# The feed-forward loop of a two-layer trunk: where the value tile's convolution taps stand in VectorE's order

## The chip, the cores and the metric

One core of one Trainium2 chip runs the whole trunk as one program. TensorE multiplies, VectorE, ScalarE and GpSimd work on tiles, SyncE issues loads. The metric is the device time of one execution in microseconds (us); lower is better.

## The reference

The input is 1024 tokens of width 1024 in float32, batch 1, two layers. Each layer has an attention part (not touched here) and this channel mixer, with D_FF = 2816 and a causal convolution of width 3 over the tokens:

```python
def conv_ffn(h, w_up, conv_w, conv_b, w_down):
    u = h @ w_up
    u = lax.conv_general_dilated(
        u, conv_w[:, None, :].astype(u.dtype), window_strides=(1,),
        padding=[(CONV_WIDTH - 1, 0)], dimension_numbers=('NWC', 'WIO', 'NWC'),
        feature_group_count=u.shape[-1]) + conv_b
    gate, val = jnp.split(u, 2, axis=-1)
    return (jax.nn.silu(gate) * val) @ w_down
...
    h = rmsnorm(x, g_ffn_pre[layer])
    f = conv_ffn(h, ffn_w_up[layer], ffn_conv_w[layer], ffn_conv_b[layer], ffn_w_down[layer])
    x = x + rmsnorm(f, g_ffn_post[layer])
```

## The kernel before, in words

Activations lie transposed: channels on the 128 partitions, 1024 tokens along the row. The 2816 hidden channels of a layer are 22 units n of 128 (HT). A unit has a gate tile and a value tile, both 128 x 1024, and each is made by multiplying the layer's input with a block of up weights. Every float32 operand is split into a top part (fp32r) and a rest, so that a product is three matmuls: top by top, top by rest, rest by top.

Units 0 and 1 (n < PLAIN) are multiplied plainly, in four parts g0, g1, v0, v1. Units 2 to 21 use a Strassen-like scheme with seven products, P1 to P7, of 12 matmuls each (4 blocks of k, 3 matmuls each, 512 columns). Its weight combinations S1 to S4 are made on GpSimd (`sums`, `last_sum`), its token combinations T1 to T4 once per layer on VectorE (`sums_of`, then `sum_rests`, with ScalarE's `sum_tops` between them). VectorE adds the products into the tiles cx (`result`, seven additions U2, C11, W, C22, U3, C21, C12; two buffers of cx by n % 2); ScalarE's `bank_copy` starts them from P1.

Then comes the convolution: ScalarE's `tap(n, v)` writes one tap with the bias into cy (v = 0 is gate, 1 is value), and VectorE's `conv_tile(n, v)` adds the other two with two multiply-adds (lines 1802 and 1805). ScalarE applies Silu to the gate tile, VectorE multiplies the two tiles (`product`, line 1811), ScalarE copies the top part (line 1432), and VectorE subtracts it to get the rest (`hid_tail`, line 1815, which raises `hid_lo`).

The hidden tile is multiplied with the down weights into eight output tiles f = 0 to 7 (`down`, lines 1127 to 1129, 6 matmuls each), into two pairs of PSUM banks by turns. VectorE adds each to the accumulator a (`add`, line 1825). `down(n, f)` waits for the add of tile f - 2, and at f = 0 and f = 4 also for its weights (items d1 and d2) and for `hid_lo`.

Weights come as loads of 512 KB that SyncE issues. GpSimd splits each half (512 columns) into a ring of five slots, an item being a cast (line 782) and a subtraction (line 784), in an order written out by hand. An item waits until the last matmul that reads the slot's former content. `plan_ring` works the slots out from the order of TensorE's steps.

The order on TensorE in the repeating step n (n = 3 to 20) is P1 P6 P2 P5 P7, then the down tile f = 0 of unit n - 1, P4, f = 1, P3, and f = 2 to 7. On VectorE it is:

```python
result(n, "U2")
product(n - 1)
result(n, "C11")
hid_tail(n - 1)
for name in ("W", "C22", "U3"):
    result(n, name)
add(n - 1, 0); result(n, "C21"); add(n - 1, 1)
conv_tile(n, 1)
add(n - 1, 2); result(n, "C12")
for f in range(3, KT):
    add(n - 1, f)
conv_tile(n, 0)
```

GpSimd's order in that step is G1, S2, G2, S1, S3, d1 (of unit n - 1), V2, S4, d2, with the sums of a unit ahead of its G1. In the last unit (n = 21) all seven products precede the eight down tiles of unit 20, whose additions follow the loop.

Of the kernel before, what the change touches and what calls it, by code (L numbers as in the profile page):

```python
# [28 lines left out]
D = 1024  # L29
KT = D // P  # L30
# [4 lines left out]
HT = DFF // P  # L35
# [32 lines left out]
PLAIN = 2  # L68
# [3 lines left out]

def steps_of(n):

    tiles = [("dn", f) for f in range(KT)]
    if n == HT:
        return tiles
    if n == 0:
        return [("up", c) for c in PARTS]
    if n < PLAIN:  # L80
        return [("up", c) for c in ("g0", "g1", "v0", "v1")] + tiles
    ups = [("up", c) for c in PRODUCTS]
    if n == HT - 1:
        return ups + tiles
    return ups[:5] + tiles[:1] + ups[5:6] + tiles[1:2] + ups[6:] + tiles[2:]


def items_of(n):

    if n == HT:  # L90
        return ["d1", "d2"]
    if n < PLAIN:
        return ["G1", "G2", "V1", "V2"] + (["d1", "d2"] if n else [])
    if n == HT - 1:
        return ["G1", "S2", "G2", "S1", "S3", "V2", "S4", "d1", "d2"]
    return ["G1", "S2", "G2", "S1", "S3", "d1", "V2", "S4", "d2"]


def last_use(n, name):

    if name[0] == "d":
        return ("dn", 3 if name == "d1" else KT - 1)
    if n < PLAIN:
        return ("up", name[0].lower() + "1")
    return ("up", [c for c in PRODUCTS if WEIGHT_OF[c] == name][0])


def plan_ring():

    when = {}  # L110
    for n in range(HT + 1):
        for st in steps_of(n):
            when[n, st] = len(when)
    free = {r: (-1 if r < RING - 1 else -2, None) for r in range(RING)}
    slot, after = {}, {}
    for n in range(HT + 1):
        for name in items_of(n):
            r = min(free, key=lambda q: (free[q][0], q))
            slot[n, name], after[n, name] = r, free[r][1]
            use = last_use(n, name)  # L120
            free[r] = (when[n, use], (n, use))
    return slot, after


RING_SLOT, FREE_AFTER = plan_ring()
N_ITEMS = sum(len(items_of(n)) for n in range(HT + 1))
N_UPS = sum(st[0] == "up" for n in range(HT) for st in steps_of(n))


def item_count(layer, n, name):  # L130

    return N_ITEMS * layer + sum(len(items_of(m_)) for m_ in range(n)) + items_of(n).index(name) + 1

# [199 lines left out]
def trunk(nc, xT, W, small, conv, lam_in, cos_in, sin_in, consts, outT):  # L333
    ctx = ExitStack()
    with ctx:
# [190 lines left out]
        def up_count(layer, n, name):  # L526
            before = [st for m_ in range(n) for st in steps_of(m_) if st[0] == "up"]
            own = [st[1] for st in steps_of(n) if st[0] == "up"]
            return N_UPS * layer + len(before) + own.index(name) + 1

# [5 lines left out]

        def conv_count(layer, n, v):

            return 2 * (HT * layer + n) + 1 + (v if n < PLAIN else 1 - v)

        def down_count(layer, n, f):
            return KT * (HT * layer + n) + f + 1
# [45 lines left out]
        def _(sp):  # L588
# [53 lines left out]
            def ffn(layer, last_unit):  # L642
                sp.wait_ge(w_split, last_unit)
                load_ffn(layer, 0, "G")
                sp.wait_ge(w_split, last_unit + 1)
                load_ffn(layer, 0, "V")
                for n in range(1, HT + 1):
                    if n < HT:
                        sp.wait_ge(item_ready, item_count(layer, n - 1, "V2"))
                        load_ffn(layer, n, "V")  # L650
                        sp.wait_ge(item_ready, item_count(layer, n - 1, "S4" if n > PLAIN else "G2"))
                        load_ffn(layer, n, "G")
                    if n >= 2:
                        sp.wait_ge(item_ready, item_count(layer, n - 1, "d2"))
                    else:
                        for spilled in x_spilled:
                            sp.wait_ge(spilled, SPILLED[2 * layer + 1])
                    load_ffn(layer, n - 1, "D")

                sp.wait_ge(up_done, up_count(layer, HT - 1, "P4"))  # L660
                sp.dma_start(x[:, :, :].rearrange("p k n -> p (k n)"), x_dram).then_inc(x_in, 16)
# [21 lines left out]
        def _(pool):  # L683
# [76 lines left out]
            def ffn(layer, before):  # L760
# [7 lines left out]
                def item(n, name):  # L768
# [4 lines left out]
                    if FREE_AFTER[n, name] is None:  # L773
                        if r < RING - 1:
                            pool.wait_ge(before[r % 2][0], before[r % 2][1])
                    else:
                        m_, (sort, what) = FREE_AFTER[n, name]
                        if sort == "up":
                            pool.wait_ge(up_done, up_count(layer, m_, what))
                        else:  # L780
                            pool.wait_ge(dn_done, down_count(layer, m_ - 1, what))
                    pool.tensor_copy(half_of(at_, 0, 0), raw[name]).then_inc(item_hi, 1)  # L782
# [20 lines left out]

                for n in range(HT + 1):
                    if PLAIN <= n < HT:
                        sums(n)
                    for name in items_of(n):
                        if name in ("G1", "V1") and n < PLAIN:
                            loaded(name[0], n)
                        elif name == "d1":  # L810
                            loaded("D", n - 1)
                        elif name == "S4":
                            last_sum(n)
                        item(n, name)
                    if n == 0:
                        norm_help(2 * layer + 1, tails=False)
# [23 lines left out]
        def _(pe):  # L840
# [220 lines left out]
            def ffn(layer):  # L1061
# [52 lines left out]
                def down(n, f):  # L1114
                    part = f // 4
                    at_ = ring[RING_SLOT[n + 1, ("d1", "d2")[part]]]
                    if f % 4 == 0:
                        pe.wait_ge(item_ready, item_count(layer, n + 1, ("d1", "d2")[part]))
                        pe.wait_ge(hid_lo, u0 + n + 1)
# [11 lines left out]

                for n in range(HT + 1):
                    for sort, what in steps_of(n):
                        if sort == "dn":
                            down(n - 1, what)
                        elif n < PLAIN:
                            plain(n, what)
                        else:
                            product(n, what)

# [23 lines left out]
        def _(act):  # L1164
# [254 lines left out]
            def ffn(layer):  # L1419
# [18 lines left out]
                act.wait_ge(up_done, up_count(layer, 0, "v1"))  # L1438
                tap(0, 1)
                sum_tops(layer, "T3")  # L1440
                gate_and_split(0)
                sum_tops(layer, "T4")
# [4 lines left out]
                tap(1, 1)  # L1447
                sum_tops(layer, "T2")
                for n in range(PLAIN, HT):
                    bank_copy(layer, n)  # L1450
                    gate_and_split(n - 1)
                    act.wait_ge(c_sum, result_count(layer, n, "C21"))
                    tap(n, 1)
                    act.wait_ge(c_sum, result_count(layer, n, "C12"))
                    act.wait_ge(hid_lo, u0 + n)
                    tap(n, 0)
# [61 lines left out]
        def _(dve):  # L1518
# [236 lines left out]
            def ffn(layer):  # L1755
# [42 lines left out]
                def conv_tile(n, v):  # L1798
                    u, t = (bank(2 * v, 2) if n < PLAIN else cx[:, 2 * (n % 2) + v, :]), cy[:, v, :]
                    count = conv_count(layer, n, v)  # L1800
                    dve.wait_ge(tap2, count)
                    dve.scalar_tensor_tensor(t[:, 1:T], u[:, 0:T - 1], cv[:, 8 * n + 4 * v + 1:8 * n + 4 * v + 2],  # L1802
# [24 lines left out]
                conv_tile(0, 0)  # L1827
                sums_of("T1")
                sums_of("T2")
                conv_tile(0, 1)  # L1830
                sums_of("T3")
                product(0)
                sum_rests("T1")
                sums_of("T4")
                hid_tail(0)
                sum_rests("T3")
                sum_rests("T4")
                conv_tile(1, 0)
                conv_tile(1, 1)
                add(0, 0)  # L1840
                sum_rests("T2", 0, 2)
                add(0, 1)
                sum_rests("T2", 2, 4)
                for f in range(2, KT):
                    add(0, f)
                for n in range(PLAIN, HT):
                    result(n, "U2")
                    product(n - 1)
                    result(n, "C11")
# [6 lines left out]
                    if n < HT - 1:  # L1856
                        add(n - 1, 1)
                    conv_tile(n, 1)
                    if n < HT - 1:
                        add(n - 1, 2)  # L1860
# [7 lines left out]
                add(HT - 2, 1)  # L1868
                add(HT - 2, 2)
                product(HT - 1)  # L1870
                add(HT - 2, 3)
                hid_tail(HT - 1)
                for f in range(4, KT):
                    add(HT - 2, f)
# [167 lines left out]
```

## Time and profile before

| | us |
|---|---|
| median of 3 runs | 2744.44 (2740.87 to 2748.14) |
| profiled execution, its own time | 2746.78 |
| span of the profiled execution | 2744.7 |
| busy TensorE (matmul) | 2495.6 (91%) |
| busy VectorE | 1957.5 (71%) |
| busy GpSimd | 1483.3 (54%) |
| busy ScalarE | 832.1 (30%) |

The span is the time from the first to the last instruction of one profiled execution; the execution's own time has a little around it. Busy time of matmuls overlaps, since they are pipelined, so two starts in a row tell the rate better than a duration. In the rows, PE is TensorE, DVE VectorE, ACT ScalarE, POOL GpSimd, SP SyncE, and L1825 is line 1825 of the kernel. What stands in brackets behind a row is the idle time in front of it and the instruction that the profile names as having ended it.

### The profile page before, as it was taken

What the parts mean: (1) busy time and instruction counts of PE and PEld (TensorE: products, weight loads), DVE (VectorE), ACT (ScalarE), POOL (GpSimd) and SP (SyncE); (2) the same over time, 40 slices, a digit from 0 to 9 for tenths busy, and PEclk for the clock granted to TensorE, in tenths of its full rate; (3) what the DMA queues carried; (4) which work ended last, traced back from release to release, by engine and by line L of the source; (5) the groups of instructions that cost most, each with busy time, mean ns of one, the idle gap of its engine ahead of it and who ended that gap; (6) DMA issues with size and microseconds to landing.
All of it is one profiled execution on the core that took longest, in us unless ns stands there. A gap on an engine that the chain in (4) does not pass through costs nothing.

```text
span 2744.7 us, 31718 instructions
## 1 busy us (share of the span) xinstructions
PE 2495.6 (91%) x11964; PEld 1978.3 (72%) x11964; DVE 1957.5 (71%) x2181; ACT 832.1 (30%) x1409; POOL 1483.3 (54%) x1153
## 2 busy tenths in 40 slices
PE   7899999879999999997799999969789999999994
PEld 4688888557777777774577787857467777777772
DVE  4476664587777777778766677653687777777778
ACT  3344442241111111113346565651331111111112
POOL 4221112437888888884531323112437888888882
PEclk9999999999999999998999999979999999999997
DMA  3121223111111211113211212032201111111112
GB/s 132 49 75 61 70 91 151 66 62 47 47 46 54 62 46 46 47 47 120 88 48 46 74 61 81 22 148 92 92 31 47 46 57 59 46 47 46 55 59 110
DMA packets 48928, 183.52 MB, mean 67 GB/s; under 512 B 5648, under 2 KB 6160, under 8 KB 45072
## 3 DMA queue, kind: packets, MB, share of 16 engines
q1 hardware_dynamic: 36880, 140.53, 16.1%
q10 hardware_dynamic: 11904, 41.05, 3.9%
q8 instruction: 93, 1.52, 0.2%
q14 instruction: 51, 0.42, 0.0%
HBM read 138.04 MB, written 29.36 MB: 61 GB/s over the span
## 4 chain that ended last, share of the span: by engine, by line
PE 54%; POOL 18%; DVE 16%; DMA 4%; ACT 4%; issue 3%; SPq 1%; ACTq 0%; POOLq 0%; DVEq 0%
POOL ring L784 8%; POOL ring L782 5%; PE ps L1111 5%; PE ps L1109 5%; PE ps L1110 5%; PE ps L1127 4%; PE ps L1129 3%; PE ps L1128 3%; PE ps L975 3%; DMA w_raw<-in_W 3%; PE ps L873 3%; PE ps L874 3%; PE ps L875 3%; PE ps L947 2%; PE ps L949 2%
## 5 line engine op out<-in xcount | busy, mean ns | idle before, releaser
L1825 DVE TENSOR_TENSOR a<-a,ps 128x1024 f32<-128x1024 f32 x336 | 408.5, 1217 | 70.9 <-PE ps L1129 64.5
L701 POOL CAST w_hi<-w_raw 128x1024 fp32r<-128x1024 f32 x62 | 67.5, 1088 | 656.0 <-PE ps L949 277.1
L1127 PE MATMUL ps<-hid,ring 128*128 128x512 f32 x704 | 293.9, 418 | 61.2 <-POOL ring L784 19.4
L1796 DVE TENSOR_TENSOR cx<-cx,ps 128x512 f32<-128x512 f32 x280 | 188.5, 685 | 208.6 <-PE ps L1111 208.2
L784 POOL TENSOR_TENSOR ring<-w_raw,ring 128x512 fp32r<-128x512 f32 x216 | 316.9, 1467 | 17.3
L1426 ACT ACTIVATE cy<-cx,cv 128x1024 f32<-128x1024 f32 x80 | 99.7, 1246 | 620.1 <-DVE cx L1796 620.1
L1128 PE MATMUL ps<-hid,ring 128*128 128x512 f32 x704 | 279.3, 397 | 0.0
L1129 PE MATMUL ps<-hid,ring 128*128 128x512 f32 x704 | 279.3, 397 | 0.0
L782 POOL CAST ring<-w_raw 128x512 fp32r<-128x512 f32 x216 | 172.1, 797 | 187.3 <-PE ps L1129 106.2
L1110 PE MATMUL ps<-h,ring 128*128 128x512 f32 x640 | 249.1, 389 | 0.0
L1109 PE MATMUL ps<-h,ring 128*128 128x512 f32 x640 | 249.1, 389 | 0.0
L1111 PE MATMUL ps<-h,ring 128*128 128x512 f32 x640 | 249.0, 389 | 0.0
L1127 PEld LDWEIGHTS ps<-hid,ring 128*128 128x128 f32 x704 | 134.6, 191 | 142.9 <-DVE a L1825 51.3
L1802 DVE SCALAR_TENSOR_TENSOR cy<-cx,cv,cy 128x1023 f32<-128x1023 f32 x80 | 154.7, 1934 | 3.0 <-ACT cy L1426 3.0
L1129 PEld LDWEIGHTS ps<-hid,ring 128*128 128x128 f32 x704 | 134.6, 191 | 30.3
L703 POOL TENSOR_TENSOR w_lo<-w_raw,w_hi 128x1024 fp32r<-128x1024 f32 x62 | 151.6, 2446 | 5.0
L1128 PEld LDWEIGHTS ps<-hid,ring 128*128 128x128 f32 x704 | 135.0, 192 | 22.7
L784 POOL TENSOR_TENSOR ring<-raw_d,ring 128x512 fp32r<-128x512 f32 x88 | 147.0, 1671 | 7.0
L873 PE MATMUL ps<-h,w_hi 128*128 128x512 f32 x352 | 140.4, 399 | 7.9 <-POOL h L722 3.7
L784 POOL TENSOR_TENSOR ring<-s,ring 128x512 fp32r<-128x512 f32 x80 | 135.5, 1694 | 6.4
L874 PE MATMUL ps<-h,w_hi 128*128 128x512 f32 x352 | 138.6, 394 | 0.0
L875 PE MATMUL ps<-h,w_lo 128*128 128x512 f32 x352 | 138.5, 393 | 0.0
(229 smaller groups left out, 6459.9 us busy)
## 6 DMA issues: line engine op xcount, KB each, us to landing
w_raw<-in_W SPq DMA_DIRECT2D x150, 512.0 KB, 3.5
raw_d<-in_W SPq DMA_DIRECT2D x44, 512.0 KB, 4.3
h<-o_dram ACTq DMA_DIRECT2D x2, 6144.0 KB, 20.7
x_dram<-x ACTq DMA_DIRECT2D x6, 2048.0 KB, 7.2
x<-x_dram SPq DMA_DIRECT2D x2, 4096.0 KB, 13.7
dsw<-draw SPq DMA_DIRECT2D x64, 128.0 KB, 2.3
o_dram<-most SPq DMA_DIRECT2D x6, 1024.0 KB, 4.2
o_dram<-dost SPq DMA_DIRECT2D x6, 1024.0 KB, 4.6
```

The source lines that it names most:

```text
L782: pool.tensor_copy(half_of(at_, 0, 0), raw[name]).then_inc(item_hi, 1)
L784: pool.tensor_tensor(half_of(at_, 0, 1), raw[name], half_of(at_, 0, 0).bitcast(F32), ALU.subtract).then_inc(item_ready, 1)
L873: pe.matmul(out, wh, xh, start=k == 0, stop=False)
L874: pe.matmul(out, wh, xl, start=False, stop=False)
L875: last = pe.matmul(out, wl, xh, start=False, stop=k == KT - 1)
L1109: pe.matmul(out, wh, xh, start=k == 0, stop=False)
L1110: pe.matmul(out, wh, xl, start=False, stop=False)
L1111: last = pe.matmul(out, wl, xh, start=False, stop=k == KH - 1)
L1127: pe.matmul(out, wh, xh, start=True, stop=False)
L1128: pe.matmul(out, wh, xl, start=False, stop=False)
L1129: last = pe.matmul(out, wl, xh, start=False, stop=True)
L1825: dve.tensor_tensor(a[:, f, :], a[:, f, :], src, ALU.add).then_inc(acc_done, 1)
```

## The change

On VectorE `conv_tile(n, 1)` leaves its place between the additions of f = 1 and f = 2. It now stands in the next step, as `conv_tile(n - 1, 1)`, behind U2 and ahead of `product(n - 1)`. ScalarE's taps keep their order; the gate tile's two multiply-adds are now the first of a unit's two pairs, so their counts are renumbered (`conv_count`, `tap_count`).

At the head of a layer, TensorE runs P1 and P2 of unit 2 before the eight down tiles of unit 0, which formerly came first. GpSimd's items follow: G1 and G2 of unit 2, the down items of unit 0, then `sums(2)` and the others. On VectorE the sums and rests of T1 to T4 are put in another order around the taps of units 0 and 1: T2's sums and the product of unit 0 come after `conv_tile(0, 1)`, T2's rests ahead of the first addition, and `product(1)` behind that addition. ScalarE applies Silu and the copy of unit 0 ahead of T3's tops, and those of unit 1 ahead of `bank_copy`. In the last unit the value tile's pair stands behind three additions. The slots of the ring in the repeating step stay as they were, and each load waits for the same item as before under a new name.

```diff
+        if n == PLAIN:
+            first = [("up", n, "P1"), ("up", n, "P2")]
+            out += first + [("dn", m_, f) for m_ in range(n - 1) for f in range(KT)]
+            ups = [u for u in ups if u not in first]
+        if n == HT - 1:
+            out += ups + tiles
+        else:
+            out += ups[:-2] + tiles[:1] + ups[-2:-1] + tiles[1:2] + ups[-1:] + tiles[2:]
...
+        if n == PLAIN:
+            out += [(n, "G1"), (n, "G2")] + [(m_, c) for m_ in range(n - 1) for c in ("d1", "d2")]
+            out += [(n, "S2"), (n, "S1"), (n, "S3")]
+        else:
+            out += [(n, c) for c in ("G1", "S2", "G2", "S1", "S3")]
...
         def conv_count(layer, n, v):
+            return 2 * (HT * layer + n) + 1 + v
+
+        def tap_count(layer, n, v):
 
             return 2 * (HT * layer + n) + 1 + (v if n < PLAIN else 1 - v)
...
-                        sp.wait_ge(item_ready, item_count(layer, n - 1, "d2"))
+                        sp.wait_ge(item_ready, item_count(layer, n - 2, "d2"))
...
                 tap(0, 1)
+                gate_and_split(0)
                 sum_tops(layer, "T3")
-                gate_and_split(0)
                 sum_tops(layer, "T4")
...
                 sum_tops(layer, "T2")
+                gate_and_split(1)
+                bank_copy(layer, PLAIN)
                 for n in range(PLAIN, HT):
-                    bank_copy(layer, n)
-                    gate_and_split(n - 1)
+                    if n > PLAIN:
+                        bank_copy(layer, n)
+                        gate_and_split(n - 1)
...
                 sums_of("T1")
+                conv_tile(0, 1)
                 sums_of("T2")
-                conv_tile(0, 1)
+                product(0)
                 sums_of("T3")
-                product(0)
+                hid_tail(0)
                 sum_rests("T1")
                 sums_of("T4")
-                hid_tail(0)
+                conv_tile(1, 0)
                 sum_rests("T3")
                 sum_rests("T4")
-                conv_tile(1, 0)
                 conv_tile(1, 1)
+                sum_rests("T2")
                 add(0, 0)
-                sum_rests("T2", 0, 2)
-                add(0, 1)
-                sum_rests("T2", 2, 4)
-                for f in range(2, KT):
+                product(1)
+                for f in range(1, KT):
                     add(0, f)
                 for n in range(PLAIN, HT):
                     result(n, "U2")
-                    product(n - 1)
+                    if n > PLAIN:
+                        conv_tile(n - 1, 1)
+                        product(n - 1)
                     result(n, "C11")
                     hid_tail(n - 1)
...
                         add(n - 1, 1)
-                    conv_tile(n, 1)
-                    if n < HT - 1:
                         add(n - 1, 2)
...
                 conv_tile(HT - 1, 0)
                 add(HT - 2, 1)
                 add(HT - 2, 2)
+                conv_tile(HT - 1, 1)
+                add(HT - 2, 3)
                 product(HT - 1)
-                add(HT - 2, 3)
+                add(HT - 2, 4)
+                add(HT - 2, 5)
                 hid_tail(HT - 1)
-                for f in range(4, KT):
+                for f in range(6, KT):
                     add(HT - 2, f)
```

## Rows read from the trace of the kernel before

**Rows 1.** Windows, one repeating step: length, busy us (instructions) of each engine, granted clock, DMA

```profile
1058.00:1089.22 31.22, 30.58 (x133) 24.43 (x132) 24.29 (x22) 5.21 (x5) 26.53 (x23) 1.00 0.17 51
```

**Rows 2.** Timeline of TensorE, first matmuls of P1, f=0, f=2, f=4, P1: start, length

```profile
1066.47 0.39 PE L1109 MATMUL ps<-h,ring 128*128 128x512 f32 x1
...
1080.08 0.39 PE L1127 MATMUL ps<-hid,ring 128*128 128x512 f32 x1
...
1088.24 0.39 PE L1127 MATMUL ps<-hid,ring 128*128 128x512 f32 x1
...
1091.59 0.47 PE L1127 MATMUL ps<-hid,ring 128*128 128x512 f32 x1 [0.47 <-POOL ring L784]
...
1097.69 0.39 PE L1109 MATMUL ps<-h,ring 128*128 128x512 f32 x1
```

**Rows 3.** Timeline of GpSimd, the same step and the next head

```profile
1080.07 1.29 POOL L784 TENSOR_TENSOR ring<-raw_d,ring 128x512 fp32r<-128x512 f32 x1
...
1086.39 1.30 POOL L784 TENSOR_TENSOR ring<-w_raw,ring 128x512 fp32r<-128x512 f32 x1
1087.62 1.61 POOL L782 CAST ring<-s 128x512 fp32r<-128x512 f32 x1
1089.31 2.14 POOL L784 TENSOR_TENSOR ring<-s,ring 128x512 fp32r<-128x512 f32 x1
...
1103.63 0.61 POOL L782 CAST ring<-w_raw 128x512 fp32r<-128x512 f32 x1
1104.32 2.15 POOL L784 TENSOR_TENSOR ring<-w_raw,ring 128x512 fp32r<-128x512 f32 x1
1106.44 1.28 POOL L801 TENSOR_TENSOR w_raw<-w_raw,s 128x512 f32<-128x512 f32 x1
1107.78 1.49 POOL L782 CAST ring<-w_raw 128x512 fp32r<-128x512 f32 x1
```

**Rows 4.** Timeline of VectorE, the same step's tail and the next head

```profile
1086.86 1.91 DVE L1802 SCALAR_TENSOR_TENSOR cy<-cx,cv,cy 128x1023 f32<-128x1023 f32 x1
1088.80 1.51 DVE L1805 SCALAR_TENSOR_TENSOR cy<-cx,cv,cy 128x1022 f32<-128x1022 f32 x1
1090.23 1.21 DVE L1825 TENSOR_TENSOR a<-a,ps 128x1024 f32<-128x1024 f32 x1
...
1103.34 0.69 DVE L1796 TENSOR_TENSOR cx<-cx,ps 128x512 f32<-128x512 f32 x1 [0.81 <-PE ps L1111]
1103.94 1.37 DVE L1811 TENSOR_TENSOR cy<-cy 128x1024 f32<-128x1024 f32 x1
...
1106.66 2.14 DVE L1815 TENSOR_TENSOR hid<-cy,hid 128x1024 fp32r<-128x1024 f32 x1
```

**Rows 5.** Timeline of ScalarE, the copy of the hidden tile

```profile
1105.35 1.06 ACT L1432 ACTIVATE hid<-cy 128x1024 fp32r<-128x1024 f32 x1 [1.73 <-DVE cy L1811]
```

**Rows 6.** Two lines of VectorE over the span: shortest, median, longest ns

```profile
L1802 DVE SCALAR_TENSOR_TENSOR cy<-cx,cv,cy x80: 1284/1956/2250, 648.6 to 2680.2; 128x1023 f32<-128x1023 f32 x80
...
L1811 DVE TENSOR_TENSOR cy<-cy x44: 1220/1386/2358, 592.8 to 2685.0; 128x1024 f32<-128x1024 f32 x44
```

**Rows 7.** Timeline of TensorE, head and end of the first feed-forward part

```profile
606.78 0.76 PE L1127 MATMUL ps<-hid,ring 128*128 128x512 f32 x1 [6.58 <-DVE hid L1815]
...
617.65 0.80 PE L1127 MATMUL ps<-hid,ring 128*128 128x512 f32 x1 [5.83 <-DVE a L1822]
...
628.25 0.40 PE L1109 MATMUL ps<-h,ring 128*128 128x512 f32 x1
...
1250.68 0.79 PE L1127 MATMUL ps<-hid,ring 128*128 128x512 f32 x1 [3.20 <-DVE a L1825]
...
1261.13 0.47 PE L1127 MATMUL ps<-hid,ring 128*128 128x512 f32 x1
```

**Rows 8.** Timeline of VectorE, head of the first feed-forward part, four rests

```profile
595.03 5.09 DVE L1781 TENSOR_TENSOR h<-a,h 128x512 fp32r<-128x512 f32 x4
```

**Rows 9.** Windows, just behind a wait at the end: columns as in the first group

```profile
1250.70:1253.00 2.30, 2.30 (x6) 1.82 (x7) 2.19 (x2) 0.07 (x1) 0.00 (x0) 0.50 0.84 347
```

More of the change, by code:

```diff
@@ L70, with tensor_steps @@
 RING = 5
[L73 to L96, printed above, removed]
+def tensor_steps():
+    out = [("up", n, c) for n in range(PLAIN) for c in (PARTS if n == 0 else ["g0", "g1", "v0", "v1"])]
+    for n in range(PLAIN, HT):
+        ups, tiles = [("up", n, c) for c in PRODUCTS], [("dn", n - 1, f) for f in range(KT)]
+        if n == PLAIN:
[6 more added lines that the diff above has]
+            out += ups[:-2] + tiles[:1] + ups[-2:-1] + tiles[1:2] + ups[-1:] + tiles[2:]
+    return out + [("dn", HT - 1, f) for f in range(KT)]
@@ new lines, in weight_items @@
+def weight_items():
+    out = [(n, c) for n in range(PLAIN) for c in ("G1", "G2", "V1", "V2")]
+    for n in range(PLAIN, HT):
+        if n == PLAIN:
[3 more added lines that the diff above has]
+            out += [(n, c) for c in ("G1", "S2", "G2", "S1", "S3")]
+        if n == HT - 1:
+            out += [(n, "V2"), (n, "S4"), (n - 1, "d1"), (n - 1, "d2")]
+        else:
+            out += [(n - 1, "d1"), (n, "V2"), (n, "S4"), (n - 1, "d2")]
+    return out + [(HT - 1, "d1"), (HT - 1, "d2")]
@@ L99, in last_use @@
 def last_use(n, name):
     if name[0] == "d":
-        return ("dn", 3 if name == "d1" else KT - 1)
+        return ("dn", n, 3 if name == "d1" else KT - 1)
     if n < PLAIN:
-        return ("up", name[0].lower() + "1")
-    return ("up", [c for c in PRODUCTS if WEIGHT_OF[c] == name][0])
+        return ("up", n, name[0].lower() + "1")
+    return ("up", n, [c for c in PRODUCTS if WEIGHT_OF[c] == name][0])
+STEPS, ITEMS = tensor_steps(), weight_items()
+UPS = [st[1:] for st in STEPS if st[0] == "up"]
@@ L108, in plan_ring @@
 def plan_ring():
[L110 to L113, printed above, removed]
     free = {r: (-1 if r < RING - 1 else -2, None) for r in range(RING)}
     slot, after = {}, {}
[L116 to L121, printed above, removed]
+    for it in ITEMS:
+        r = min(free, key=lambda q: (free[q][0], q))
+        slot[it], after[it] = r, free[r][1]
+        use = last_use(*it)
+        free[r] = (STEPS.index(use), use)
@@ L122, in plan_ring @@
     return slot, after
 RING_SLOT, FREE_AFTER = plan_ring()
-N_ITEMS = sum(len(items_of(n)) for n in range(HT + 1))
-N_UPS = sum(st[0] == "up" for n in range(HT) for st in steps_of(n))
 def item_count(layer, n, name):
-    return N_ITEMS * layer + sum(len(items_of(m_)) for m_ in range(n)) + items_of(n).index(name) + 1
+    return len(ITEMS) * layer + ITEMS.index((n, name)) + 1
 SMALL = {}
@@ L526, in up_count @@
         def up_count(layer, n, name):
-            before = [st for m_ in range(n) for st in steps_of(m_) if st[0] == "up"]
-            own = [st[1] for st in steps_of(n) if st[0] == "up"]
-            return N_UPS * layer + len(before) + own.index(name) + 1
+            return len(UPS) * layer + UPS.index((n, name)) + 1
         def result_count(layer, n, name):
@@ L776, in item @@
                     else:
-                        m_, (sort, what) = FREE_AFTER[n, name]
+                        sort, m_, what = FREE_AFTER[n, name]
                         if sort == "up":
@@ L780, in item @@
                         else:
-                            pool.wait_ge(dn_done, down_count(layer, m_ - 1, what))
+                            pool.wait_ge(dn_done, down_count(layer, m_, what))
                     pool.tensor_copy(half_of(at_, 0, 0), raw[name]).then_inc(item_hi, 1)
@@ L802, in last_sum @@
                     pool.wait_ge(w_sum, 4 * ((HT - PLAIN) * layer + n - PLAIN) + 4)
-                for n in range(HT + 1):
-                    if PLAIN <= n < HT:
+                for n, name in ITEMS:
+                    if n >= PLAIN and name == ("S2" if n == PLAIN else "G1"):
                         sums(n)
[L807 to L815, printed above, removed]
+                    if name in ("G1", "V1") and n <= PLAIN:
+                        loaded(name[0], n)
+                    elif name == "d1":
+                        loaded("D", n)
+                    elif name == "S4":
+                        last_sum(n)
+                    item(n, name)
+                    if (n, name) == (0, "V2"):
                         norm_help(2 * layer + 1, tails=False)
@@ L1115, in down @@
                     part = f // 4
-                    at_ = ring[RING_SLOT[n + 1, ("d1", "d2")[part]]]
+                    at_ = ring[RING_SLOT[n, ("d1", "d2")[part]]]
                     if f % 4 == 0:
-                        pe.wait_ge(item_ready, item_count(layer, n + 1, ("d1", "d2")[part]))
+                        pe.wait_ge(item_ready, item_count(layer, n, ("d1", "d2")[part]))
                         pe.wait_ge(hid_lo, u0 + n + 1)
@@ L1130, in down @@
                     last.then_inc(dn_done, 1)
[L1132 to L1139, printed above, removed]
+                for sort, n, what in STEPS:
+                    if sort == "dn":
+                        down(n, what)
+                    elif n < PLAIN:
+                        plain(n, what)
+                    else:
+                        product(n, what)
             pe.wait_ge(consts_ready, 1)
@@ L1800, in conv_tile @@
                     count = conv_count(layer, n, v)
-                    dve.wait_ge(tap2, count)
+                    dve.wait_ge(tap2, tap_count(layer, n, v))
                     dve.scalar_tensor_tensor(t[:, 1:T], u[:, 0:T - 1], cv[:, 8 * n + 4 * v + 1:8 * n + 4 * v + 2],
```

## The prediction

> **What bounds the kernel now.** I read the windows first. In the stretch of one repeating FFN step TensorE is busy for nearly the whole stretch at clock 1.00, VectorE for 24 of 31 us, GpSimd for 26.5 [rows 1]. So TensorE sets the pace, and what is left to win or lose is the difference between its issue rate and its period. Its own timeline gives both [rows 2]: from P1's first matmul (1066.47) to the first down tile's (1080.08) stand 60 matmuls, 0.2267 us each. A step has 132 of them, 29.92 us, and repeats every 31.22 us (1066.47 to 1097.69). The missing 1.30 us lie in the run of down tiles f=2 to f=7: 36 matmuls are 8.16 us, and 1088.24 to 1097.69 is 9.45.
>
> The largest of those gaps is in front of f=4, at 1091.59. The profile puts it down to GpSimd's L784 [rows 2]; that is the first thing not to believe. L784 at 1089.31 is the rest of S2 of the next step. What f=4 needs from GpSimd is item d2, whose rest ended at 1081.36 (1080.07 and 1.29) [rows 3], ten microseconds earlier. Its other wait is for add(f=2), and VectorE's add at 1090.23 ended at 1091.44, within 0.02 us of L784's end [rows 4]. That add stood behind the two multiply-adds of `conv_tile(n, 1)`, 1086.86 to 1090.31. So the change aims at a real wait: VectorE is late at the tail of each step, though it has idle time.
>
> **The change, part by part.** *The tail of a step (n = 2 to 20, 19 in each layer).* Without the two multiply-adds, add(1) is done before f=2 is issued, and the bank pair turns over by itself. From f=2's first matmul as zero: a tile's last matmul starts at 1.13 and lasts 0.39, so add(2) runs 1.56 to 2.78 (1.22 us, by the row of add(2)). A matmul follows its add by 0.15 at f=4 (1091.44 to 1091.59), so f=4 starts at 2.93 where it could at 2.72. C12 starts at 2.69 and add(3) 0.60 behind it, 3.29 to 4.51. f=5 starts at 4.56 where 4.36 was possible. f=6 is not held, f=7 waits for add(5) by 0.12. The first matmul behind a wait costs about 0.1 more. Waits 0.53, these extras 0.29, and 0.1 for the slightly slower rate seen between 1091.59 and 1097.69: 0.92 in place of 1.30, a gain of **0.38 us** a step. The bounds are 0 (if the wait at f=4 were GpSimd's) and 1.30.
>
> *The head of a step (n = 3 to 20, 18 in each layer).* The same two instructions now stand between U2 and `product(n-1)`, and behind the product wait ScalarE's copy of the hidden tile, then `hid_tail`, and for its `hid_lo` TensorE's tile f=0. That tile is 60 matmuls into the step: it can start at **13.60 us** after P1's start. Today `hid_tail` ends at 11.1 (1108.80 less 1097.69), 2.5 us ahead. The moved work takes 3.45 where it stands now. So this stall is new, and its size turns on how VectorE and GpSimd stand in each other's way.
>
> The rows show that way. The first multiply-add takes 1.28 us at its shortest and 1.96 in the median; the product, of the same kind and width, 1.22, 1.39 and up to 2.36 [rows 6]. The long ones are those issued while a GpSimd instruction runs, and conversely. At 1086.86 VectorE issues while L784 (1086.39) runs until 1087.69. Subtract 1.28 from its end at 1088.77 and it began to work at 1087.49, 0.2 before GpSimd's end. GpSimd's cast at 1087.62, 0.61 long when alone, took 1.61: it began at about 1088.62, 0.15 before VectorE's end [rows 3, 4]. The two take turns, each waiting out nearly the whole of the other's instruction. A product has the same overlap of about 0.15.
>
> With this rule I replay the head. Zero is P1's start; GpSimd's times are those of the later rows of [rows 3] less 1097.69, and its V2 cast at 5.94 stays there, since its place depends on P1's and P6's ends.
> - U2 starts at 5.65 (waits for P6, as now); the first multiply-add is issued at 6.25, during V2's cast (to 6.55): works 6.38 to 7.66.
> - GpSimd's rest of V2, issued at 6.63, works 7.52 to 8.81. The second multiply-add, issued at 7.69, waits for it: 8.61 to 9.89.
> - GpSimd's sum L801 (1.28 us) then works 9.75 to 11.04. The product, issued at 9.92, waits for it: 10.89 to 12.11.
> - ScalarE's copy, 1.06 us [rows 5], 12.15 to 13.21. GpSimd's cast of S4 11.97 to 12.58 and its rest 12.66 to 13.95; `hid_tail`, issued at 13.25, works 13.81 to 15.04 (1.23 us of work; I take the product's 1.22 for it).
> - f=0 starts 0.15 later, at 15.19.
>
> That is 1.59 behind 13.60, and with the extra of a first matmul **1.68 us** a step. Afterwards VectorE catches up: add(0) follows f=0's end at once, C21 waits for P4, so the tail above stands as computed, shifted. GpSimd's items stay far ahead of TensorE (d2 is ready some ten microseconds before f=4), so its delay costs nothing. The queue of loads is moved past nothing: each load waits for the same item as before.
>
> The Trainium skill, page "SBUF — State Buffer", section "SBUF: two separate sides", says that a VectorE instruction with two SBUF inputs and a GpSimd instruction share one port pair as an exclusive lock, held for the whole instruction by whichever started first. This trace agrees, by the 1.61 us of the 0.61 us cast. By that rule the moved pair costs 3.6 us plus a longer product and the sum is the one below; by the median durations of its present place it would be the first rival.
>
> The bounds of the head: with no turn lost, U2 at 5.65, then 0.60, 1.31, 1.31, 1.25, 0.04, 1.06, 0.04 and 1.23 give 12.49, ahead of 13.60: no stall. With the four VectorE instructions at the longest of their kind (2.25, 2.25, 2.36, 2.36 [rows 6]) f=0 would start at 16.8, 1.6 us later than replayed. I take the replay, as it rests on the GpSimd instructions that do stand there, and keep both ends for the range.
>
> *The first three units.* TensorE idles 6.58 us before the first down tile and 5.83 before its third [rows 7], the second time because add(0,0) stands behind eight rests and four multiply-adds. Now P1 and P2 of unit 2 (24 matmuls, 5.44 us) come first. But P1 needs the banks that `conv_tile(1, 0)` frees and P2 those of `conv_tile(1, 1)`, behind the eight rests of T3 and T4; and GpSimd's sums of unit 2, formerly ahead of them, now run at the same time as these rests, since they follow the down items. Four rests beside GpSimd's work took 5.09 us [rows 8], 1.27 each. My estimate from these durations: `conv_tile(1, 0)` ends and P1 starts near 603; eight rests of 1.27 bring VectorE to 613 and `conv_tile(1, 1)`, 2.6, to 615.5, where P2 starts; the idle time before it will cost the clock, so that P2 takes some 5 us and the first down tile starts near 620.5. Eight tiles, paced by eight copies of 1.2 and the product of unit 1 between them, end near 633, and P6 brings P5 to 635.6. Today P1 starts at 628.25 [rows 7] and P5 three products (8.16) later, at 636.4. Gain **1 us** a layer; bounds 5.4 gained (both products fill idle time) and 4 lost (P2 and all behind it later by the eight turns lost, 8 x 0.66 = 5.3, less that 1).
>
> *The last unit.* `conv_tile(21, 1)` no longer stands before add(20,0), which today holds up f=2 by 1.2 us, but the 3.20 us wait in front of f=3 stays, as `conv_tile(21, 0)` does [rows 7]. So f=3, now at 1250.68, starts some 1.5 earlier: that add follows f=0's end and no longer C12 and the taps. From f=3 to dn(21,0) it is 10.45 us today (to 1261.13). After: add(2) 1.2, `conv_tile(21, 1)` 2.6, add(3) 1.2, the product 1.2, add(4) and add(5) 2.3, `hid_tail` 1.2, add(6) 1.2, back to back on VectorE, 10.9. That is **1 us** gained a layer, between 0 (the taps lose turns to GpSimd's last items) and 2.5.
>
> **Sum.** 36 x 1.68 = 60.5, less 38 x 0.38 = 14.4, less 2 x 1 and 2 x 1: plus 42 us. The profiled execution took 2746.78 us (span 2744.7, the rest outside it), 2.3 above the median of 2744.44, so the profile after should show about 2787 span and the median about **2786 us**, 1.5% slower. About 0.3%, 8 us, is what a measurement tells from no change.
>
> **Rivals.**
> - *The moved pair at the price of its present rows.* If the turns fall no worse than today (3.45 us for the pair, 1.37 for the product, 2.15 for `hid_tail`), `hid_tail` ends at 14.40 and f=0 starts at 14.55, 0.95 late, with the extra of a first matmul 1.04: 36 x 1.04 - 18.4 = +19, 2763 us. For it: those are measured durations. Against: GpSimd's V2 rest and L801 are fixed in the pair's way.
> - *The other side: no turns lost.* If `hid_lo` comes by 13.60, the head costs nothing and only the gains stay: 14.4 + 4 = 18 us, 2726 us, faster. It decides at 1.4 us less than the replay's 15.04. Against it: GpSimd has work queued from 5.94 to 15 with hardly a gap.
> - *The clock falls at each new stall.* After 3.20 us of idleness TensorE ran at 0.50, its level of 1.2 GHz [rows 7, 9], while steps with gaps of up to 0.6 us keep 1.00, the level of 2.4 GHz [rows 1]. The new gap of 1.6 lies between. Half clock through one product of each of 36 steps (2.72 us more) adds 98: about 2884.
> - *The change frees nothing at the tail.* If f=4 did wait for GpSimd, the 14.4 are not won: 2800.
>
> **Chances and range.** Replay 0.62 (2774 to 2798 by itself); present prices 0.14; no gain at the tail 0.05; clock 0.05; other side 0.07; a mixture within 0.3% 0.07. The range of 8 in 10 takes the first and the fourth rival: 2757 to 2804. Faster 0.07, same 0.07, slower 0.86.
>
> **What would show it.** Right: f=0 of steps 3 to 20 has an idle of some 1.6 us, put down to VectorE's L1815 (the line of `hid_tail`) or to whichever GpSimd instruction ends there; L784 no longer precedes f=4 by a gap of 0.6; period near 32.5 us; the product takes about 2.2. Wrong: `hid_tail` ending before f=0's turn, a clock under 1.00 inside the loop, or a head that moves by more than 5 us a layer.

## The result, and the profile after

The changed kernel takes 2782.04 us (median of 4 runs, 2779.03 to 2783.23) against 2743.73 before: a ratio of 1.0137, interval 1.0119 to 1.0154. That is 38 us slower; the forecast was 2786, 42 us slower. The span of the profiled execution went from 2744.7 to 2781.4.

From the first matmul of P1 in unit 3 to that in unit 21 the changed kernel's 18 steps take 32.41 us each in both layers, where they took 31.29 (31.30 and 31.28; the step in [rows 2] is one of the shorter ones). The timeline of TensorE of one step after, at the first matmuls of P1, f=0, f=2, f=4 and the next P1, answers to [rows 2]:

```profile
1076.94 0.39 PE L1112 MATMUL ps<-h,ring 128*128 128x512 f32 x1
...
1092.06 0.47 PE L1130 MATMUL ps<-hid,ring 128*128 128x512 f32 x1 [1.35 <-issue]
...
1100.32 0.39 PE L1130 MATMUL ps<-hid,ring 128*128 128x512 f32 x1
...
1103.25 0.47 PE L1130 MATMUL ps<-hid,ring 128*128 128x512 f32 x1
...
1109.35 0.39 PE L1112 MATMUL ps<-h,ring 128*128 128x512 f32 x1
```

f=0 comes 15.12 us after P1 instead of 13.61. At the other end f=4 follows f=2 by 2.93 instead of 3.35, and from f=2 to the next P1 it is 9.03 instead of 9.45. Over all steps of the first layer the means are 15.12 against 13.61 and 9.03 against 9.53: 1.51 lost at the head, and 0.10 more within f=0 (its first matmul); 0.50 gained at the tail.

VectorE in the same step, from U2 to `hid_tail`, and the addition of f=2 (answers to [rows 4]):

```profile
1082.58 0.69 DVE L1801 TENSOR_TENSOR cx<-cx,ps 128x512 f32<-128x512 f32 x1 [0.80 <-PE ps L1114]
1083.18 1.39 DVE L1807 SCALAR_TENSOR_TENSOR cy<-cx,cv,cy 128x1023 f32<-128x1023 f32 x1
1084.61 2.19 DVE L1810 SCALAR_TENSOR_TENSOR cy<-cx,cv,cy 128x1022 f32<-128x1022 f32 x1
1086.91 2.13 DVE L1816 TENSOR_TENSOR cy<-cy 128x1024 f32<-128x1024 f32 x1
...
1090.16 1.79 DVE L1820 TENSOR_TENSOR hid<-cy,hid 128x1024 fp32r<-128x1024 f32 x1 [0.53 <-ACT hid L1434]
...
1101.88 1.22 DVE L1830 TENSOR_TENSOR a<-a,ps 128x1024 f32<-128x1024 f32 x1 [2.86 <-PE ps L1132]
```

GpSimd beside it (answers to [rows 3]); the last row is the rest of S2:

```profile
1082.89 0.61 POOL L786 CAST ring<-w_raw 128x512 fp32r<-128x512 f32 x1
1083.58 2.15 POOL L788 TENSOR_TENSOR ring<-w_raw,ring 128x512 fp32r<-128x512 f32 x1
1085.68 2.27 POOL L805 TENSOR_TENSOR w_raw<-w_raw,s 128x512 f32<-128x512 f32 x1
1088.02 1.49 POOL L786 CAST ring<-w_raw 128x512 fp32r<-128x512 f32 x1
1089.59 1.29 POOL L788 TENSOR_TENSOR ring<-w_raw,ring 128x512 fp32r<-128x512 f32 x1
...
1100.36 1.29 POOL L788 TENSOR_TENSOR ring<-s,ring 128x512 fp32r<-128x512 f32 x1
```

Read the two fences against each other. Every long instruction of the one engine overlaps a running one of the other: the second multiply-add (2.19) lies across V2's rest, the product (2.13) across L805, `hid_tail` (1.79) across S4's rest. At the tail, where the pair had stood, VectorE has nothing to do for 2.86 us ahead of the addition of f=2. The windows of this step, of its end of P7 and the wait for f=0, and of P1 at the layer's head (columns as in [rows 1]):

```profile
1076.94:1109.35 32.41, 31.00 (x134) 24.46 (x132) 24.85 (x21) 5.21 (x5) 26.61 (x22) 1.00 0.15 49
1089.86:1092.06 2.20, 0.85 (x5) 0.41 (x3) 1.90 (x2) 0.27 (x1) 2.20 (x2) 1.00 0.08 13
601.30:606.00 4.70, 4.70 (x11) 3.74 (x12) 4.70 (x4) 1.34 (x2) 4.16 (x3) 0.50 0.01 3
```

The clock stays at 1.00 through the new wait. At the head of the layer it does not. TensorE there: P1 and P2 of unit 2, the first down tile, P5 of unit 2; and the first tile of the last unit (answers to [rows 7]):

```profile
601.30 0.77 PE L1112 MATMUL ps<-h,ring 128*128 128x512 f32 x1 [4.94 <-DVE cy L1810]
...
612.70 0.77 PE L1112 MATMUL ps<-h,ring 128*128 128x512 f32 x1 [5.94 <-DVE cy L1810]
...
617.71 0.40 PE L1130 MATMUL ps<-hid,ring 128*128 128x512 f32 x1
...
633.00 0.39 PE L1112 MATMUL ps<-h,ring 128*128 128x512 f32 x1
...
1275.72 0.47 PE L1130 MATMUL ps<-hid,ring 128*128 128x512 f32 x1 [0.47 <-DVE a L1830]
```

Everything ahead of this feed-forward part ran 3.83 us earlier in this profile (T1's sums start at 573.02, at 576.85 before), so 633.00 stands for 636.83, where P5 began at 636.4 before. The two long waits changed their places and lost 1.5 of their 12.4 us (6.58 and 5.83 before, 4.94 and 5.94 now).

The last unit begins its own down tiles 36.7 us after its P1 (1239.00), 38.4 before. That holds for the first layer alone: in the second it is 37.0 after and 36.9 before. In the kernel before the clock differs between the two layers: in the first it was 0.50 for 6.80 us, from near the end of the 3.20 us wait of [rows 7]; in the second, behind waits of 2.20 and 2.26 us, it was 1.00. In the changed kernel, behind waits of 2.67 and 2.94 us, it was 0.50 for about 3.4 us in both. The windows, of the kernel before and then of the changed one:

```profile
1249.50:1256.30 6.80, 5.62 (x13) 4.45 (x14) 6.05 (x5) 3.40 (x3) 1.90 (x1) 0.50 0.60 251
2680.00:2692.80 12.80, 9.42 (x36) 6.48 (x37) 11.81 (x11) 3.55 (x4) 0.10 (x1) 1.00 0.33 141
```

```profile
1265.90:1269.30 3.40, 3.40 (x10) 2.62 (x9) 3.37 (x4) 0.00 (x0) 0.00 (x0) 0.51 0.96 407
2720.00:2723.40 3.40, 3.40 (x10) 2.61 (x9) 3.36 (x4) 0.00 (x0) 0.00 (x0) 0.50 0.47 202
```

### The profile page after: what moved, and what is told of

The parts are those of the page before. It is cut to its first block, busy times and chain, and to the rows that moved or that the text cites. A ratio compares the mean times of both kernels' runs of the same rounds, so it can differ in the third digit from the quotient of the medians.

```text
span 2781.4 us, 31720 instructions
## 1 busy us (share of the span) xinstructions
PE 2509.0 (90%) x11964; PEld 1977.3 (71%) x11964; DVE 1969.9 (71%) x2181; ACT 832.0 (30%) x1409; POOL 1486.1 (53%) x1153
## 4 chain that ended last, share of the span: by engine, by line
PE 59%; DVE 15%; POOL 14%; issue 5%; ACT 4%; DMA 2%; SPq 1%; ACTq 0%; POOLq 0%; DVEq 0%
POOL ring L788 7%; PE ps L1130 7%; PE ps L1132 5%; PE ps L1131 5%; PE ps L1112 4%; PE ps L1114 4%; PE ps L1113 4%; POOL ring L786 4%; POOL w_raw L805 3%; PE ps L978 3%; PE ps L876 3%; PE ps L878 3%; PE ps L877 3%; PE ps L950 2%; PE ps L952 2%
## 5 line engine op out<-in xcount | busy, mean ns | idle before, releaser
L1112 PE MATMUL ps<-h,ring 128*128 128x512 f32 x640 | 253.0, 395 | 22.9 <-DVE cy L1810 22.9
L1113 PE MATMUL ps<-h,ring 128*128 128x512 f32 x640 | 252.3, 394 | 0.0
L1114 PE MATMUL ps<-h,ring 128*128 128x512 f32 x640 | 252.0, 394 | 0.0
L1112 PEld LDWEIGHTS ps<-h,ring 128*128 128x128 f32 x640 | 122.1, 191 | 50.4 <-issue 24.8
L876 PE MATMUL ps<-h,w_hi 128*128 128x512 f32 x352 | 140.3, 399 | 8.0 <-POOL h L726 3.9
L1810 DVE SCALAR_TENSOR_TENSOR cy<-cx,cv,cy 128x1022 f32<-128x1022 f32 x80 | 145.1, 1814 | 2.8
L1114 PEld LDWEIGHTS ps<-h,ring 128*128 128x128 f32 x640 | 122.1, 191 | 25.8
L1113 PEld LDWEIGHTS ps<-h,ring 128*128 128x128 f32 x640 | 122.2, 191 | 25.6
```

The lines of the kernel that those rows point to most:

```text
L876: pe.matmul(out, wh, xh, start=k == 0, stop=False)
L1112: pe.matmul(out, wh, xh, start=k == 0, stop=False)
L1113: pe.matmul(out, wh, xl, start=False, stop=False)
L1114: last = pe.matmul(out, wl, xh, start=False, stop=k == KH - 1)
```

## The experiments

The theory: the moved pair stands in a chain from P6 to f=0, and its price is set by the turns that VectorE and GpSimd take; the tail's gain is real and smaller. The rivals tested: the head of the layer loses the time; the pair has a price of its own, whatever GpSimd does; VectorE is late as a whole; f=4 had waited for GpSimd, as the profile says.

| kernel | us | ratio to before, interval | mean step, us | f=0 after P1 |
|---|---|---|---|---|
| before | 2743.73 | | 31.29 | 13.61 |
| changed | 2782.04 | 1.0137 (1.0119 to 1.0154) | 32.41 | 15.12 |
| head put back | 2784.34 | 1.0149 (1.0127 to 1.0170) | 32.41 | 15.12 |
| new head only | 2740.67 | 0.9988 (0.9974 to 1.0001) | 31.23 | 13.61 |
| V2 behind hid_lo | 2742.31 | 1.0000 (0.9987 to 1.0013) | 31.27 | 13.67 |
| V2 behind the product | 2720.71 | 0.9928 (0.9911 to 0.9945) | 30.83 | 13.63 |
| P4 first, pair moved | 2722.95 | 0.9921 (0.9897 to 0.9944) | 30.80 | 16.33 |
| P4 first, pair at its old place | 2745.78 | 1.0013 (1.0003 to 1.0023) | 31.29 | 16.33 |
| P4 first, C12 ahead of add(2) | 2710.73 | 0.9895 (0.9877 to 0.9913) | 30.53 | 16.33 |
| before, S2 behind add(2) | 2736.66 | 0.9967 (0.9956 to 0.9979) | 31.08 | 13.61 |

The mean step is that of the 18 steps between the P1 of unit 3 and that of unit 21, taken over both layers of the profiled execution; f=0 is the mean of the same 36 steps. Ratios compare with runs of the kernel before on the same chip, whose medians were 2742.68 (the runs with the head put back, the new head only, V2 behind hid_lo, and P4 first with the pair moved), 2741.49 (V2 behind the product and the other two with P4 first) and 2745.03 (S2 behind add(2)).

**Head put back.** The first three units as before, the loop as changed.

```diff
-            first = [("up", n, "P1"), ("up", n, "P2")]
+            first = []
...
-                conv_tile(0, 1)
                 sums_of("T2")
-                product(0)
+                conv_tile(0, 1)
                 sums_of("T3")
-                hid_tail(0)
+                product(0)
...
```

> The changed kernel with its first three units put back as they were; the moved pair in the loop and the order in the last unit stay. If the loss comes from the loop alone, as forecast, the steps stay at 32.41 us and the time stays near the changed kernel's 2782: by the forecast's gain of 1 us a layer for the new head 2784, by the trace of the changed kernel (P5 of unit 2 comes 59.98 us after T1's sums, 59.56 before) 2781. The rival, that the rearranged head causes the loss, expects about 2744.

It measured 2784.34, with steps of 32.41. The loss is the loop's.

**New head only.** The loop and the last unit as before, the first three units as changed.

```diff
...
                     if n > PLAIN:
-                        conv_tile(n - 1, 1)
                         product(n - 1)
...
                         add(n - 1, 1)
+                    conv_tile(n, 1)
+                    if n < HT - 1:
                         add(n - 1, 2)
...
```

> The kernel before with only the first three units in the changed order; loop and last unit as they were. Forecast's theory: steps of 31.29 us as before and, with 1 us gained a layer at the head, 2742; by the trace of the changed kernel 2744 to 2745. The rival, that the head causes the loss, expects about 2782.

It measured 2740.67, 0.9988 of before, with an interval that just takes in 1. With the run above (2.3 more than the changed kernel) this fits the forecast's gain of about 1 us a layer, but neither run can tell it from nothing: in the profiled execution the steps alone, 31.23 for 31.29, make 2 us of difference.

**V2 behind hid_lo.** GpSimd is made to stay idle during most of the chain.

```diff
+                    if name == "V2" and PLAIN < n < HT - 1:
+                        pool.wait_ge(hid_lo, HT * layer + n)
                     item(n, name)
```

> The changed kernel, and in steps 3 to 20 GpSimd's item V2 also waits for hid_lo of that step, so that hardly a GpSimd instruction runs beside the moved pair, the product and hid_tail. If the turns between the two engines set the price, the second multiply-add takes 1.28 in place of 2.19, the product 1.22 in place of 2.13, hid_tail 1.23 in place of 1.79, hid_lo comes about 12.5 us after P1 and f=0 is not held at 13.60: steps of about 30.9, 36 x 1.5 less, 2728 us. If the pair has its price by itself, the lengths stay, f=0 still starts near 15.1 and the time stays at 2782. A third outcome: the delayed V2 holds P4 (needed at 14.96, ready by my reckoning at 14.6), and what the turns give back is lost there.

The third outcome: 2742.31. In the step read here the chain lost its long lengths (the second multiply-add 1.28, product 1.23, `hid_tail` 1.23; only the first, 1.96, still met the rest of d1). Over the 36 steps f=0 was held in 4, by 0.3 to 0.9 us, in the mean by 0.07. But the delayed V2 ended at 1078.32, and a row each of GpSimd's and TensorE's timelines shows who waited for it, P4:

```profile
1077.03 1.29 POOL L788 TENSOR_TENSOR ring<-w_raw,ring 128x512 fp32r<-128x512 f32 x1
```

```profile
1078.37 0.50 PE L1114 MATMUL ps<-x_r,ring 128*128 128x512 f32 x1 [0.19 <-POOL ring L788]
```

In the mean of the 36 steps P4 starts 1.63 us after f=0 instead of 1.36 and takes 2.86 instead of 2.72: 0.41 us a step, nearly all of what the next run wins over this one.

**V2 behind the product.** The same with an earlier release: `pool.wait_ge(hid_f, HT * layer + n)` in the same place.

> The changed kernel, and in steps 3 to 20 GpSimd's item V2 waits for the product of the unit before (hid_f) in place of hid_lo. With V2 behind hid_lo the pair, the product and hid_tail lost their long lengths, f=0 was hardly held, and P4 waited for V2 instead (V2 ready 15.3 us after P1, needed at 14.96). Released by the product, V2 should be ready near 12.5 and hid_tail should lose one turn to it at most and end near 13.4. If turns at the port are the whole price of the moved pair, neither f=0 nor P4 is held, the step is 30.8 and the time about 2725. If something else keeps f=0 near 15.1, the time stays at 2742 or above.

It measured 2720.71: the whole loss is gone, and the tail's gain stays. VectorE's pair, product and `hid_tail`, and GpSimd's V2, in a step of this kernel:

```profile
1058.78 1.28 DVE L1809 SCALAR_TENSOR_TENSOR cy<-cx,cv,cy 128x1023 f32<-128x1023 f32 x1
1060.10 1.28 DVE L1812 SCALAR_TENSOR_TENSOR cy<-cx,cv,cy 128x1022 f32<-128x1022 f32 x1
1061.48 1.23 DVE L1818 TENSOR_TENSOR cy<-cy 128x1024 f32<-128x1024 f32 x1
...
1063.84 2.01 DVE L1822 TENSOR_TENSOR hid<-cy,hid 128x1024 fp32r<-128x1024 f32 x1 [0.53 <-ACT hid L1436]
```

```profile
1062.78 0.61 POOL L786 CAST ring<-w_raw 128x512 fp32r<-128x512 f32 x1 [4.23 <-DVE cy L1818]
```

Only `hid_tail` still takes a turn (2.01), and f=0 starts at 13.60 to 13.66 in all steps but one (14.35). VectorE's instructions and their order are those of the changed kernel; only GpSimd's moved. So the pair has no price of its own large enough to hold f=0.

**P4 first, pair moved.** VectorE's chain is left as it is, and TensorE is given a product to do meanwhile.

```diff
-            out += ups[:-2] + tiles[:1] + ups[-2:-1] + tiles[1:2] + ups[-1:] + tiles[2:]
+            out += ups[:-1] + tiles[:2] + ups[-1:] + tiles[2:]
...
-            out += [(n - 1, "d1"), (n, "V2"), (n, "S4"), (n - 1, "d2")]
+            out += [(n, "V2"), (n - 1, "d1"), (n, "S4"), (n - 1, "d2")]
...
-                    if n < HT - 1:
-                        add(n - 1, 0)
                     result(n, "C21")
                     if n < HT - 1:
+                        add(n - 1, 0)
                         add(n - 1, 1)
```

> The changed kernel, and in steps 3 to 20 TensorE runs product P4 before the down tile f=0 (then f=0, f=1, P3, f=2 to 7), with V2 ahead of d1 on GpSimd and C21 ahead of the first addition on VectorE. The turns between VectorE and GpSimd stay. If the wait of f=0 for hid_lo is the whole loss of a step, f=0 now may start at 16.3, behind hid_lo at about 15.0, nothing waits, and a step takes 29.92 plus the tail's 0.87, about 30.8: 36 x 1.6 less, 2724 us, faster than the kernel before too. If VectorE is late as a whole, the wait shows up again in front of P3 or f=2 and the time stays near 2782.

2722.95, steps of 30.80: beyond the tail's 0.87 nothing waits. The chain is as late as in the changed kernel (`hid_tail` ends 15.02 us after P1 in the mean of the steps), only f=0 no longer meets it. `hid_tail` and f=0 in a step of this kernel, whose P1 starts at 1027.59:

```profile
1040.81 1.80 DVE L1820 TENSOR_TENSOR hid<-cy,hid 128x1024 fp32r<-128x1024 f32 x1 [0.53 <-ACT hid L1434]
```

```profile
1043.91 0.39 PE L1130 MATMUL ps<-hid,ring 128*128 128x512 f32 x1
```

VectorE as a whole has room; it was one chain that was late.

**P4 first, pair at its old place.** The order of TensorE as in the last run, VectorE's pair between add(1) and add(2) as before, and with it VectorE's order in the last unit.

> P4 ahead of f=0 as in the run with P4 first, but the value tile's pair at its old place between the additions of f=1 and f=2; the head as changed. If the moved pair's gain at the tail is real (9.52 to 9.04 us from f=2 to the next P1) and P4's place by itself gives nothing, this has steps of about 31.3 and 2741 us, 18 slower than P4 first with the pair moved. If P4's place made the gain, it is at 2723 too.

2745.78, steps of 31.29, exactly those of the kernel before. P4's place gives nothing by itself; the moved pair gives 0.49 a step once its chain is covered. The expectation was 2741, and 18 us above the run with the pair moved; it is 23 above. By the two traces 19 of them stand in the tails of the steps and 3 in the last units. Why the time is 4 us above the kernel before on its chip, with the same steps, stays open. This run's trace also repeats the coincidence of [rows 2]: TensorE's f=4, GpSimd's rest of S2, VectorE's add(2):

```profile
1053.78 0.47 PE L1130 MATMUL ps<-hid,ring 128*128 128x512 f32 x1 [0.54 <-POOL ring L788]
```

```profile
1051.50 2.14 POOL L788 TENSOR_TENSOR ring<-s,ring 128x512 fp32r<-128x512 f32 x1
```

```profile
1052.42 1.21 DVE L1830 TENSOR_TENSOR a<-a,ps 128x1024 f32<-128x1024 f32 x1
```

The rest ends at 1053.64, the addition at 1053.63. It is no accident: both follow the end of the second multiply-add (1052.50), and alone the one takes 1.29 us and the other 1.22. In the kernel before the two ends lie within 0.02 us of each other in 35 of the 36 steps.

**S2 behind add(2), in the kernel before.** This breaks the coincidence.

```diff
+                    if name == "S2" and n >= PLAIN + 2:
+                        pool.wait_ge(acc_done, down_count(layer, n - 2, 2))
                     pool.tensor_copy(half_of(at_, 0, 0), raw[name]).then_inc(item_hi, 1)
```

> The kernel before, and from step 3 on GpSimd's item S2 of the next unit also waits for the addition of f=2, so that S2's rest can no longer end when that addition ends. If f=4 waits for the addition (the forecast's reading), f=4 still has a gap, but starts ahead of S2's rest, and only 0.23 earlier than now, since the second multiply-add is no longer held by S2's cast (1.28 in place of 1.51): about 3.1 us behind f=2 in place of 3.35, steps of about 31.05, 2735 us. If f=4 waited for GpSimd, as the profile names it, f=4 would move behind the delayed rest, some 1.9 us later, and the step would grow to about 33, 2805 us.

2736.66. TensorE's f=4, VectorE's add(2), GpSimd's cast of S2:

```profile
1083.31 0.47 PE L1129 MATMUL ps<-hid,ring 128*128 128x512 f32 x1 [0.28 <-DVE a L1827]
```

```profile
1081.95 1.22 DVE L1827 TENSOR_TENSOR a<-a,ps 128x1024 f32<-128x1024 f32 x1
```

```profile
1083.30 0.61 POOL L784 CAST ring<-s 128x512 fp32r<-128x512 f32 x1 [3.66 <-DVE a L1827]
```

f=4 starts 0.14 behind the addition's end, while S2's cast only begins. So it doesn't wait for S2's rest, which the profile had named.

**P4 first, C12 ahead of add(2).** The order that the runs point to; the lines compare with the run with P4 first and the pair moved.

```diff
                         add(n - 1, 0)
                         add(n - 1, 1)
-                        add(n - 1, 2)
                     result(n, "C12")
                     if n < HT - 1:
-                        for f in range(3, KT):
+                        for f in range(2, KT):
                             add(n - 1, f)
```

> P4 first with the pair moved, and VectorE's addition C12 ahead of add(2) in place of behind it: P3 is done before f=2 and VectorE idles 2.9 us there, while C12 now stands between add(2) and add(3) and holds f=5. By the same reckoning as in the forecast f=5 is no longer held (0.2 and the extra 0.1 of a first matmul): steps of 30.5 in place of 30.8, 38 x 0.3 less than 2723, 2712 us. If C12 costs nothing there, 2723.

2710.73, steps of 30.53: the fastest of all, 1.0% under the kernel before. Of a step, 0.61 us is left above TensorE's 29.92.

## Why the prediction was right

The direction, the place and nearly the size came out as forecast: 38 us for 42, inside the range.

- *What f=4 waits for.* The addition of f=2, not GpSimd; shown by the run with S2 delayed. The rival of no gain at the tail falls, also by the 0.50 us that the tail gained.
- *The tail of a step.* f=4 at 2.93 and f=5 at 4.56 after f=2 were forecast and are in the trace (f=5 starts at 1104.88). The remainder is 0.87 for a forecast 0.92. The gain is 0.50 for 0.38: 0.05 by the remainder, 0.07 because one step of 1.30 us of waits stood for a mean of 1.37.
- *The head of a step.* The replay gave lengths of 1.41, 2.20, 2.19 and 1.79 for the four instructions; they are 1.39, 2.19, 2.13 and 1.79. `hid_tail` was to end 15.04 after P1 and ends at 15.01 (1091.95), f=0 at 15.12 for 15.19. With 0.10 for the first matmul that is 1.61 for 1.68. The price by the pair's present rows, 0.95 late, falls. The Trainium skill, page "SBUF — State Buffer", section "SBUF: two separate sides", calls this an exclusive lock for the whole instruction. The trace agrees up to the last 0.14 to 0.21 us of the other engine's instruction: the second multiply-add took 2.19 us, and takes 1.28 when GpSimd stays away; the pair took 3.58 for the 3.6 by that rule.
- *The clock.* It stayed at 1.00 through all 36 steps with their waits of 1.35 us, as the forecast took as likelier. The trace of the kernel before had rows nearer than the 3.20 us that the rival went by: the waits of 2.20 and 2.26 us at the end of the second layer, with 1.00 behind them.
- *The first three units.* Forecast 1 us gained a layer; the traces of before and after show 0.4 to 0.5 lost up to P5 of unit 2. Over all ten traces it is 84.3 us from unit 0's first matmul to that P5 with the new head and 84.2 with the old. The timed runs give about 1 gained, within their error. So no gain is shown. The steps of it were off by more than the sum: P1 came 2 us later than the walk said, and it already ran at half clock (0.50) after its idle 4.94 us, which the walk gave to P2 alone.
- *The last unit.* Forecast 1 us gained a layer; 1.7 came in the first and nothing in the second (36.9 before, 37.0 after). Over all ten traces it is 37.85 us to the unit's own down tiles with the old order and 36.95 with the new, 0.9 gained in the mean. The old order scatters from 36.8 to 39.3, and its four longest are the four with 6.8 us of half clock.
- *What the profile would name.* The wait of f=0 is put down to "issue", not to VectorE or GpSimd as forecast; only the end of `hid_tail` 0.11 ahead of it tells. The idle time is 1.35 us, where some 1.6 were to be seen.

By rows of the two profiled executions: the 36 steps cost 20 us in either layer, together 40.2, where the sum had 36 x 1.30 = 46.8. The first three units with the rest of unit 2's step cost 0.2 a layer, where the sum had 2.8 gained in the two layers together. The last units, to their last matmul, gained 2.1. The parts that the change doesn't touch came out 1.7 shorter, 3.8 ahead of the first feed-forward part and 2.1 the other way between the two; the start of that part varies from 545.8 to 553.9 us over the ten traces. That makes the 36.8 us by which the spans differ. So the mechanism and its main terms are borne out, and the total is nearer than its terms: 6.6 us too much for the steps stood against 3.1 too little for the first three units. That part is luck.

## What to carry to other kernels

Work that is moved out of a busy run of one engine into idle time is free only if no chain passes through that idle time: count from the event that opens it to the first instruction that needs its end, with the lengths that the instructions will have at the new place. A wait that can't be shortened can be covered by moving independent work of the waiting engine ahead of it. Here the change paid only once its chain was covered in that way (0.9921) or shortened by moving GpSimd's work out of it (0.9928). A releaser that the profile names is a guess by time: check what the waiting instruction asks for, above all where two ends coincide.

## What the runs showed of the hardware that had not been expected

The turns of VectorE and GpSimd could be replayed to within 0.06 us: if the length that each has alone is taken off the ends of the 236 lengthened multiply-adds, products and `hid_tail`s of the changed kernel, the blocked instruction works from 0.14 to 0.21 us before the other's end. In the kernel before, all 78 first multiply-adds (line 1802, both inputs in SBUF) that were issued while GpSimd ran took 1.36 us or more, the other two 1.28. And moving only GpSimd's item, with VectorE's and TensorE's orders left as they were, took about 60 us off the changed kernel (2782.04 to 2720.71; 57 by the two ratios), more than the change cost.
